# Expert stage: where VectorE makes the first half of the next gate weight's lower part

### What does this kernel compute?

```python
def expert_block(args):
    xblk, e = args                                   # xblk: 128 x 1024
    hid = jax.nn.silu(xblk @ e_gate[e]) * (xblk @ e_up[e])   # 1024 x 512 each
    return hid @ e_down[e]                           # 512 x 1024
yb = lax.map(expert_block, (xb, block_expert)).reshape(P, D)
```

### Which lines change?

In the last block of an expert DVE makes both halves of the next `wg_lo` after the second `lower`, where until now it made only the second half; the first half stood between `hidden(0)` and `hidden(1)`. The wait on `g_mm` that stood ahead of the first half falls away with it (what follows waits on later products of PE). Nothing else is changed; no instruction on data is added or left out.

```diff
                 hidden(0, "u0_mm", "hid0")
-                if following is not None:
-                    need(dve, g_mm=b + 1)
-                    split(following, GATE, (0,))
                 hidden(1, "gu_mm", "hid")
                 lower(0, "h_hi0", "h_lo0")
                 lower(1, "h_hi", "h_lo")
                 if following is not None:
-                    split(following, GATE, (1,))
+                    split(following, GATE)
                 inputs(b + 1, b + 1)
```

### What did one profiled run look like?

The page is one execution under the profiler, slowest core; times in us unless marked ns, Lnnn a source line. Parts: engine busy times, 40 slices in busy tenths (PEclk is TensorE's granted clock), DMA queues, the critical chain, the costliest instruction groups (busy, mean ns, idle before and its releaser), DMA issues. The chain is left out here.

```text
span 2000.0 us, 23708 instructions
## 1 busy us (share of the span) xinstructions
PE 1748.4 (87%) x8624; PEld 1217.2 (61%) x8625; DVE 965.0 (48%) x1084; ACT 681.3 (34%) x990; POOL 312.7 (16%) x296
## 2 busy tenths in 40 slices
PE   2899799795999999999999799997399999999930
PEld 1765344344777777777777343454388888888820
DVE  6347253665232323322332363454656756684738
ACT  2110122221233323323332000112367767775722
POOL 0006010112212122111211230011000010000135
PEclk9999899897999999999999899997599999999975
DMA  8534202006210010001000542221667947796453
GB/s 321 201 112 158 105 21 74 21 21 215 65 37 21 26 37 21 21 26 37 21 26 10 194 147 86 84 74 74 207 249 250 374 169 254 272 360 225 179 218 128
DMA packets 101095, 257.16 MB, mean 129 GB/s; under 512 B 6081, under 2 KB 24129, under 8 KB 97985
## 3 DMA queue, kind: packets, MB, share of 16 engines
q1 hardware_dynamic: 86976, 207.63, 29.5%
q10 hardware_dynamic: 7888, 26.48, 3.4%
q0 software_dynamic: 6192, 22.55, 3.0%
HBM read 208.93 MB, written 47.71 MB: 128 GB/s over the span
## 5 line engine op out<-in xcount | busy, mean ns | idle before, releaser
L965 PE MATMUL ps<-hT,ring 128*128 128x512 f32 x512 | 254.2, 599 | 18.3 <-DVE m_S L884 18.3
L549 PE MATMUL ps<-hT,ring 128*128 128x512 f32 x448 | 197.4, 600 | 10.2 <-PEq L125 10.2
L549 PEld LDWEIGHTS ps<-hT,ring 128*128 128x128 f32 x448 | 85.8, 193 | 120.5 <-issue 120.5
L846 ACT COPY m_x<-ps 128x512 f32<-128x512 f32 x112 | 65.6, 586 | 271.6 <-PE ps L953 153.7
L965 PEld LDWEIGHTS ps<-hT,ring 128*128 128x128 f32 x512 | 83.4, 193 | 50.8 <-issue 50.8
L934 DVE TENSOR_TENSOR m_S<-m_X,ps 128x512 f32<-128x512 f32 x16 | 11.0, 686 | 162.3 <-PE ps L953 162.3
L816 POOL TENSOR_TENSOR m_o<-m_x,consts 128x512 f32<-128x512 f32 x48 | 65.4, 1390 | 151.4 <-ACT m_x L846 151.4
L1582 POOL COPY idx<-slots 128x1 int32 (+1 forms) x27 | 8.0, 294 | 467.8 <-PE ps L1708 423.6
L1649 DVE TENSOR_TENSOR wg_lo<-wg,wg_hi 128x2048 fp32r<-128x2048 f32 x32 | 73.5, 2299 | 14.2 <-ACT wg_hi L1618 9.7
L1607 ACT ACTIVATE xT<-ps,modc 128x128 f32<-128x128 f32 x208 | 75.8, 479 | 3.6 <-PE ps L1708 3.6
L1618 ACT CAST wg_hi<-wg 128x2048 fp32r<-128x2048 f32 x32 | 59.4, 1907 | 40.2 <-PEq L1518 29.5
(11 more groups left out here) (342 smaller groups left out, 3769.2 us busy)
## 6 DMA issues: line engine op xcount, KB each, us to landing
wg<-e_gate_dram SPq DMA_DIRECT2D x16, 2048.0 KB, 11.4
wu<-e_up_dram SPq DMA_DIRECT2D x16, 2048.0 KB, 10.0
wd<-e_down_dram SPq DMA_DIRECT2D x16, 2048.0 KB, 12.0
mod_w<-w_mod_dram SPq DMA_DIRECT2D x24, 1024.0 KB, 5.3
ys_scratch<-yst ACTq DMA_DIRECT2D x25, 512.0 KB, 6.2
ring<-w_in_dram SPq DMA_DIRECT2D x10, 1024.0 KB, 6.3
ys_scratch<-nought SPq DMA_DIRECT2D x1, 8704.0 KB, 39.1
ring<-w_in_dram SPq DMA_DIRECT2D x16, 512.0 KB, 3.6
```

Source lines behind the costliest of these rows:

```text
L549: ins = pe.matmul(bank(m % 4), ring[:, n // 2 % 3, n % 2, kc, :], hT[:, kc, h * 512:(h + 1) * 512], start=(kc == 0), stop=(kc == KC - 1))
L846: act.copy(dst[:], quads(b)).then_inc(S[done], 1)
L965: ins = pe.matmul(bank(6 + h), ring[:, 0, q, kc, :], hT[:, kc, h * 512:(h + 1) * 512], start=(kc == 0), stop=(kc == KC - 1))
```

### How fast was the old version?

| | |
|---|---|
| median of 3 runs | 2002.66 us (1999.26 to 2004.38) |
| profiled execution, its time / its span | 2001.72 us / 2000.0 us |
| busy share of the span | PE 87%, PEld 61%, DVE 48%, ACT 34%, POOL 16% |
| mean granted TensorE clock | 0.947 |
| `wg_lo` on DVE, both halves of 16 experts | 32 x 2299 ns, 73.5 us |
| `wu_lo` and `wd_lo` on DVE | 32 x 2284 ns and 32 x 2285 ns |
| load of `wg`, issue to landing | 16 x 2048 KB, median 11.4 us |

### Did it help?

The kernel needs nearly the same time, 0.42% more.

| | before | after |
|---|---|---|
| median of 13 runs each | 2002.75 us (1999.26 to 2007.78) | 2011.03 us (2005.99 to 2015.39) |
| span of the profiled execution | 2000.0 us | 2009.4 us |
| first to last start of `wu_lo` in the expert stage | 438.23 us | 445.61 us |

The ratio is 1.0042, with a 95% interval of 1.0033 to 1.0052: the changed kernel is slower by 8.3 us. The third line is worked out from the timelines: the first `wu_lo` starts at 1442.76 us before and at 1444.67 us after, the last at 1880.99 and 1890.28. So 7.4 us of the profiled 9.4 us arise inside the expert stage; another 1.9 us are there before the stage begins, in code that the change does not touch. That start moves by itself: in the five profiled executions of this document in which nothing ahead of it was edited it lies between 1441.79 and 1446.54 us. The price of the change is therefore read inside the stage.

What follows compares the result with a forecast made beforehand. PE was taken as nearly always busy but waiting for DVE, which works in order. Several-block experts cost 6.4 us and one-block ones 5.6 us, in sum 12 us: 2014.7 us, predicted as 2014.5 us, range 2007 to 2020 us.

Steps and rivals of the forecast that it cites:

- 2.3 us move: In several-block experts, the moved `wg_lo` half, less DVE's idle time, delays `yst`, `wu_lo` and PE's up product: 6.4 us.
- the earlier product buys nothing: In the 7 one-block experts PE gets the product earlier, but `h_hi` waits behind load-bound `wg_hi`; DVE never regains the time.
- 0.8 us on each of the 7: In one-block experts the next gate load is issued some 1 us late, priced at 0.8 us each: 5.6 us.
- the strongest way to the other side: Later loads share less and land sooner; one-block experts keep the freed 7.8 us, others hide the half: about 1995 us.

### Why it came out slower, as predicted, and which step missed

The change was forecast to cost 12 us (2014.5 us); it cost 8.3 us (2011.03 for 2002.75 us, ratio 1.0042, interval 1.0033 to 1.0052). The main cause is VectorE's order of work: the half of `wg_lo`, the next gate weight's lower part (2.3 us), that now stands behind the SwiGLU product delays `x_lo`, `yst` and `wu_lo`, and TensorE, nearly always busy, waits for `wu_lo` 11.7 us in 15 experts, where it had waited 4.7 us (in one several-block expert 1.03 us for 0.31). Two experiments show it. With the gate weight's load cut to an eighth in either order, nothing waits for that load, and the new order is still 8.3 us slower than the old (2003.21 for 1994.93 us). With the moved half cut to a quarter of its columns, in the changed order, the wait for `wu_lo` is back at 0.3 us, and the kernel takes 2000.44 us.

Step by step:

- **"2.3 us move, DVE's idle 1.12 and 0.17 us hide a part, 0.8 us remain, in 8 experts with several blocks: 6.4 us."** Right in mechanism and nearly in size. From one `wu_lo` to the next these experts went from 36.94 to 37.67 us, 0.68 to 0.76 us each and 5.8 us in all. The Trainium skill (VectorE: DVE Perf Modes, the section on the TRN2 errata) gives an fp32 `tensor_tensor` add on n elements as (n + 151) / 0.96 ns, 2291 ns for 2048; for the subtraction here the trace agrees, with a median of 2292 ns and a mean of 2299 ns for a half of `wg_lo`. It also says (PSUM — Partial Sum Buffer, Engine vs sequencer instructions) that VectorE's queue is strictly first in, first out; by that rule nothing behind the moved half can slip ahead of it, and the trace agrees: `x_lo`, `yst` and `wu_lo` start one behind the other with no idle time left.
- **"In the one-block experts the earlier product buys nothing: `h_hi` stands behind `wg_hi` on ScalarE, `wg_hi` waits for its load, and VectorE never gets the time back."** This is the step that missed. TensorE's wait for the product, 7.8 us in 7 experts, is gone, and a wait of 8.1 us for `h_hi` stands in its place, as forecast. But `x_hi` too comes sooner, 7.10 us after the start of `wg_hi` for 8.31, and VectorE had 1.20 and 0.19 us of idle time ahead of `x_lo` and `yst` in these experts as well. The prediction counted such idle time in the experts with several blocks and left it out here. From `wg_hi` to the next `wu_lo` each of the 7 took 11.4 us for 12.0, and that gave back 3.7 us which the sum had at nothing.
- **"From `wg_hi` to the next load's issue 9.4 us for 8.36, and 0.8 us on each of the 7: 5.6 us."** The 9.4 us came out exactly (9.40). From `wu_lo` to `wg_hi`, where a late load counts, the 7 experts grew by 5.3 us; less the 3.7 us, the one-block experts cost 1.6 us and not 5.6. That 5.3 lies so near to 5.6 is partly luck: measured against the next `wu_lo` the load was issued 1.4 to 1.6 us later and not 1 us, and the load did not take equally long everywhere. In the two experts that follow another one-block expert the time from issue to `wg_hi` stayed at 11.4 to 11.5 us, and `wg_hi` came 1.5 and 1.7 us later (the whole expert 1.0 and 1.1 us). In the five that follow an expert with several blocks this time fell from 11.1 to 12.2 us to 10.5 to 10.9 us, and `wg_hi` came only 0.4 us later on average (the whole expert 0.1 us sooner). The prediction took the landing time as fixed and priced this relief only as a part of the strongest way to the other side.
- **Why the load was quicker in those five** stays open. Before the change it was issued 2.5 us after the gather of the next tokens (1533.28 and 1535.76 us in the expert shown), now 4.7 us after it (1535.72 and 1540.40 us), and the gather takes 7.4 us to land in the median of the stage, so the two share the DMA engines for less time. The Trainium skill (DMA: Bandwidth & Descriptors, Queues, rings and completion order) says that each DMA engine takes turns between the queues that have work for it; by that rule a load that overlaps less with the gather ends sooner. The trace agrees only in part. In the two experts that follow a one-block expert this distance grew as well, from 3.3 to 5.1 and 5.2 us, and the load took as long as before; with the shortened half, 3.1 us after the gather, it took only 10.4 to 10.7 us in the same five. No run moved the gather alone.

In the sum 5.8 and 1.6 us are 7.4 us, which is what the expert stage grew by in the two profiled executions (445.61 for 438.23 us from the first to the last `wu_lo`); the measured medians lie 8.3 us apart, and for the 0.9 us between them no run gives a cause. A later load alone, in the old order (issued behind `x_lo`, about 2.4 us later), left the several-block experts at 36.90 to 36.98 us and cost 20.7 us in the one-block ones, 12.2 us ahead of `wg_hi` and 8.5 us behind it in four experts with a fallen TensorE clock. So a late load can cost much, and it has its part in the one-block experts, but it is not the main cause: it does nothing in the several-block experts, where 5.8 of the 7.4 us arise.

### What carries over to other kernels?

Work taken off an engine's queue ahead of one consumer lands ahead of the next: before moving it, count the idle time that the engine has behind the new place, for only that much is hidden. Count it in every kind of pass through the loop: here it was 1.12 and 0.17 us in the experts with several blocks and 1.20 and 0.19 us in those with one. A wait that goes away and comes back under another name, as TensorE's for the product did for `h_hi`, may still have bought something: follow the path on to where the next pass begins, which here was 0.5 us shorter. A load issued later need not land later by the same amount: from issue to reader it took less time than before in five experts and the same in two.

### What did the runs show of the hardware?

- A load of 2048 KB is not a constant of the kernel: from issue to the start of its reader it took 11.1 to 12.2 us in five experts and 10.5 to 10.9 us when it was issued about 1.5 us later against the rest of the stage; in two others it took 11.4 to 11.5 us at either place.
- With the load issued still later in the old order, TensorE stood idle for 3.30 and 3.27 us in two experts, and the granted clock of the 10.5 and 11 us around it was 0.68 and 0.69 where it had been 1.00: a pair of 128x512 products took 1.20 us, then 1.05 us, for 0.70 and 0.63 us in an expert where the idle time had been 2.88 us. Single products of 0.63 us for 0.40 and a clock of 0.68 fit the lower of the clock's two levels, 1.2 for 2.4 GHz, for part of the stretch. The clock also fell, to 0.74 over 6.5 us, after idle times of 2.50 and 2.45 us in the two experts that came right behind those with 2.88 and 3.01 us, in which it had stayed up. The first two took 25.0 us, the next two 23.0 us, and the three with the clock up 21.5 to 22.0 us.
